# The next head's q projection issued in units inside the current head's gates and inverse

## The edit

The q slab of the next head leaves the window. It is computed one column group (one bank of PSUM) at a time, 24 products each, in banks 7, 5 and 6, and these products are issued in pieces: 36 in the first part of the current head, 30 between the levels of the inverse, and 6 behind it. VectorE empties the three banks one by one. The window then holds three slabs: the scan beside k and v, and beside z the sample scan, the tail, the norm of k and the norm of the output, whose last parts run into the next head. SiLU of z and its product with the scan's output move into the window of the head itself. Some intermediate results use other banks, loads are issued earlier, and the first and the last head have code of their own. The core of the diff (removed lines of the rewritten window functions are left out):

```diff
-    KK_BANK, QK_BANK, VT_BANK = (3, 5, 7), (4, 6, 3), (4, 5, 6)
+    KK_BANK, QK_BANK, VT_BANK, PA_BANK = (3, 5, 3), (4, 6, 4), (5, 6, 3), (4, 3, 4)
+    NEXT_BANK = (7, 5, 6)
+    UNIT = 3 * KC
+
+    def next_q(pe, h, first, last):
+
+        if isinstance(h, int) and h == H - 1:
+            return
+        n = in_slab(h + 1, 0)
+        for i in range(first, last):
+            g, k, t = i // UNIT, i % UNIT // 3, i % 3
+            if i == 0:
+                pe.wait_ge(w_lo.sem, w_lo.at(n.n))
+                pe.wait_ge(a_tc.sem, a_tc.at(h))
+                pe.wait_ge(q_ln.sem, q_ln.at(2 * h + 1, 2))
+                if not isinstance(h, int) or h > 0:
+                    pe.wait_ge(o_ln.sem, o_ln.at(h - 1, 2))
+            elif i % UNIT == 0:
+                pe.wait_ge(d_vk.sem, d_vk.at(h, g))
+            w, x = ((WH, XH), (WH, XL), (WL, XH))[t]
+            mm = nc.tensor.matmul(PS[:, NEXT_BANK[g], 0:WIDTH[g]], w[n.slot][:, k, :], x[:, k, g * GRP:g * GRP + WIDTH[g]],
+                                  start=i % UNIT == 0, stop=i % UNIT == UNIT - 1)
+            if i % UNIT == UNIT - 1:
+                mm.then_inc(a_un.sem if g < 2 else w_used.sem, 1)
 
     def delta_pre_tensor(pe, h):
+        next_q(pe, h, 0, 6)
...
             mm.then_inc(d_pg.sem, 1)
+        next_q(pe, h, 6, 12)
         pe.wait_ge(q_mu.sem, q_mu.at(2 * h + 1))
         for G in range(NG):
+            if G == 1 and not (isinstance(h, int) and h == 0):
+                pe.wait_ge(o_ln.sem, o_ln.at(h - 1, 3))
             if G == 2:
-                pe.wait_ge(d_lt.sem, d_lt.at(h, 1))
+                next_q(pe, h, 12, 18)
+                pe.wait_ge(d_lt.sem, d_lt.at(h, 2))
             for other, bank in ((1, KK_BANK[G]), (0, QK_BANK[G])):
                 for x in range(3):
                     c = cols(3 * G + x)
                     mm = nc.tensor.matmul(PS[:, bank, cols(x)], QKV[1][:, c], QKV[other][:, c], start=True, stop=True)
             mm.then_inc(d_kk.sem, 1)
-        pe.wait_ge(a_si.sem, a_si.at(4 * h + 2))
+        next_q(pe, h, 18, 24)
+        pe.wait_ge(a_si.sem, a_si.at(h))
         for G in range(NG):
             pe.wait_ge(d_ec.sem, d_ec.at(h, G + 1))
-            pe.wait_ge(d_lt.sem, d_lt.at(h, G + 2))
...
             mm.then_inc(d_tk.sem, 1)
+        next_q(pe, h, 24, 36)
...
             for x in range(3):
                 for v in range(2):
                     r = half_rows(v)
-                    mm = nc.tensor.matmul(PS[r, 7 - G % 2, hcols(x)], AT[r, 0, 3 * G + x, :], EYE[r, :],
+                    mm = nc.tensor.matmul(PS[r, PA_BANK[G], hcols(x)], AT[r, 0, 3 * G + x, :], EYE[r, :],
...
@@ -795,6 +846,8 @@
             half(r)
             if r >= 1:
                 join(r - 1)
+            if r % 3 == 2 and r < 15:
+                next_q(pe, h, 36 + 2 * (r - 2), 42 + 2 * (r - 2))
...
+        next_q(pe, h, 66, 72)
 
     def scan_u(pe, h, t):
 
         if t == 0:
             pe.wait_ge(d_tu.sem, d_tu.at(h))
-            pe.wait_ge(d_wc.sem, d_wc.at(h))
         else:
+            if t == 1:
+                pe.wait_ge(d_wc.sem, d_wc.at(h))
...
     def delta_window_tensor(pe, h, g):
 
+        for s in range(1, 4):
             if g is not None:
                 n = in_slab(g, s)
                 pe.wait_ge(w_lo.sem, w_lo.at(n.n))
+            for k in range(KC):
+                if s < 3:
+                    t = 4 * (s - 1) + k // 2
+                    if k % 2 == 0:
+                        scan_u(pe, h, t)
+                    else:
+                        scan_o(pe, h, t)
+                elif k == 0:
+                    scan_sample_u(pe, h)
+                elif k == 1:
+                    scan_sample_o(pe, h)
+                if g is not None:
+                    if s == 2 and 3 <= k < 6:
+                        pe_norm(pe, q_pe, q_sq, q_ln, 2 * g, k - 3)
+                    if s == 3 and k == 2:
+                        tail_tensor(pe, g)
+                    if s == 3 and 2 <= k < 5:
+                        if k == 3:
+                            pe.wait_ge(a_tc.sem, a_tc.at(g))
+                        pe_norm(pe, q_pe, q_sq, q_ln, 2 * g + 1, k - 2)
+                if s == 3 and k == 3:
+                    scan_sample_state(pe, h)
+                if s == 3 and k >= 6:
+                    pe_norm(pe, o_pe, o_sq, o_ln, h, k - 6)
+                if g is not None:
+                    if s == 1 and k == 0:
                         pe.wait_ge(d_wc.sem, d_wc.at(h))
+                    if s > 1 and k == 0:
+                        first_products(pe, n)
                     else:
+                        mm = slab_products(n, 0, XH, XL, [k], KC)
             if g is not None:
                 mm.then_inc(w_used.sem, 1)
+        pe_norm(pe, o_pe, o_sq, o_ln, h, 2)
...
-            if r == 10:
+            if r == 12 and slab is not None:
                 hi_slab(act, slab)
...
     def delta_window_scalar(act, h, g):
+
+        for x in range(4):
+            if x == 1 and g is not None:
+                hi_slab(act, in_slab(g, 2))
+            u_scalar(act, h, x)
+            o_scalar(act, h, x)
+            if x == 2 and g is not None:
+                silu(act, g, 0)
+                exp_ln_set()
+
+        for x in range(4):
+            if x == 1 and g is not None:
+                hi_slab(act, in_slab(g, 3))
+            if x == 2 and g is not None:
+                norm_ln(act, q_pe, q_ln, 2 * g, 0, 1.0)
+            u_scalar(act, h, 4 + x)
+            if x == 2 and g is not None:
+                norm_ln(act, q_pe, q_ln, 2 * g, 1, 1.0)
+            o_scalar(act, h, 4 + x)
+            if x == 0 and g is not None:
+                act.wait_ge(a_si.sem, a_si.at(g, 1))
+                act.wait_ge(d_at.sem, d_at.at(h))
+                act.wait_ge(d_py.sem, d_py.at(h))
+                act.wait_ge(d_pw.sem, d_pw.at(h))
+                norm_square(act, q_sq, QKV[0][:, 0:TP])
+            if x == 2 and g is not None:
+                norm_ln(act, q_pe, q_ln, 2 * g, 2, 1.0)
+        if g is not None:
+            norm_exp(act, q_ln, 2 * g)
+            silu(act, g, 1)
+        silu_z(act, h)
+        exp_ln_set()
+
+        sample_u_t_scalar(act, h)
+        if g is not None:
+            act.wait_ge(a_si.sem, a_si.at(g, 2))
+            norm_square(act, q_sq, QKV[1][:, 0:TP])
+        sample_u_scalar(act, h)
+        if g is not None:
+            hi_slab(act, in_slab(g + 1, 0))
+        o_scalar(act, h, U - 1)
+        if g is not None:
+            tail_scalar(act, g)
+            act.wait_ge(q_mu.sem, q_mu.at(2 * g))
+            for c in range(3):
+                norm_ln(act, q_pe, q_ln, 2 * g + 1, c, 1.0)
+        else:
+            act.wait_ge(d_at.sem, d_at.at(h))
+            act.wait_ge(d_py.sem, d_py.at(h))
+            act.wait_ge(d_pw.sem, d_pw.at(h))
+        act.wait_ge(d_oc.sem, d_oc.at(h))
+        norm_square(act, o_sq, OR[:, :])
+        if g is not None:
+            norm_exp(act, q_ln, 2 * g + 1)
+            silu(act, g, 2)
+            exp_ln_set()
+            act.wait_ge(q_mu.sem, q_mu.at(2 * g + 1))
+        for c in range(3):
+            norm_ln(act, o_pe, o_ln, h, c, 1.0 / DH)
+        norm_exp(act, o_ln, h)
 
...
-                dve.wait_ge(d_ec.sem, d_ec.at(h, r - 3))
+            elif r == 2 and slab is not None:
+                evacuate_q(dve, h + 1, 0)
+            elif r in (5, 8, 11):
+                c = slice((r // 3 - 1) * GW, r // 3 * GW)
+                dve.wait_ge(d_ec.sem, d_ec.at(h, r // 3))
                 nc.vector.tensor_tensor(QD[:, c], QD[:, c], QKV[0][:, c], ALU.mult)
-            elif r == 12:
+            elif r == 14 and slab is not None:
                 lo_slab(dve, slab)
...
+    def evacuate_q(dve, g, b):
+
+        n = in_slab(g, 0).n
+        p, q = RP[0], RS[0]
+        o = TAPS - 1
+        bank = NEXT_BANK[b]
+        if b == 0:
+            dve.wait_ge(a_cv.sem, a_cv.at(3 * g - 1))
+            nc.vector.tensor_copy(q[:, :, 0:o], SCT[:, 0, ds(g, 1), :, :].rearrange("p a b w -> p (a b) w"))
+        if b < 2:
+            dve.wait_ge(a_un.sem, a_un.at(g - 1, b + 1))
+            nc.vector.tensor_tensor(p[:, o + b * GRP:o + (b + 1) * GRP], PS[:, bank, 0:GRP], RSTD[:, b * GRP:(b + 1) * GRP],
+                                    ALU.mult).then_inc(a_ev.sem, 1)
+            return
+        dve.wait_ge(w_used.sem, w_used.at(n))
+        r = SEQ - 2 * GRP
+        nc.vector.tensor_tensor(p[:, o + 2 * GRP:o + SEQ], PS[:, bank, 0:r], RSTD[:, 2 * GRP:SEQ], ALU.mult)
+        nc.vector.tensor_tensor(q[:, :, o:o + NQ], PS[:, bank, r:r + NS].rearrange("p (b q) -> p b q", b=NB),
+                                RSTD[:, SEQ:T].rearrange("p (b q) -> p b q", b=NB), ALU.mult).then_inc(a_ev.sem, 1)
+        dve.wait_ge(a_ev.sem, a_ev.at(n, 3))
+        dve.wait_ge(a_tp.sem, a_tp.at(g - 1))
+        nc.vector.tensor_copy(TAIL[:, 0, 0:o], p[:, SEQ:SEQ + o])
```

(205 more changed lines are left out.)

193 lines of the change are left out of this document (54 added, 139 removed).

## The computation

```python
proj = x @ w_in                                    # q, k, v, z of every head, and the gates
qkv, conv_new = causal_conv(proj[..., :A_CONV_W], conv_buf, conv_w)
qkv = jax.nn.silu(qkv)
...
q = l2norm(...) * A_DK ** -0.5;  k = l2norm(...);  v = ...
o, s_fin = gated_delta_rule(q, k, v, g, beta, s0, chunk)
o = rmsnorm(o, o_norm) * jax.nn.silu(z)
y = o.reshape(bsz, length, A_V_W) @ w_out

def gated_delta_rule(q, k, v, g, beta, s0, chunk):
    ...
    m = jnp.eye(chunk) + lower                     # lower = strict part of decay * k k^T * beta
    sol = lax.linalg.triangular_solve(m, rhs, left_side=True, lower=True, unit_diagonal=True)
    ...
    s_fin, o = lax.scan(step, s0, ...)             # one step per chunk, state carried
```

## The kernel as it stood

| | |
|---|---|
| median of 3 runs | 3514.18 us (3508.65 to 3519.09) |
| span of the profiled execution | 3506.3 us |
| TensorE products busy | 3292.3 us, 94% of the span |
| weight loads of TensorE | 3147.2 us, 90% |
| VectorE busy | 1518.9 us, 43% |
| ScalarE busy | 1131.2 us, 32% |
| GpSimd busy | 611.6 us, 17% |
| DMA queue of the loads and stores | 15.2% of 16 engines' span |

### One profiled run, no edit

The page is one execution under the profiler, slowest core; times in us unless marked ns, Lnnn a source line. Parts: engine busy times, 40 slices in busy tenths (PEclk is TensorE's granted clock), DMA queues, the critical chain, the costliest instruction groups (busy, mean ns, idle before and its releaser), DMA issues. The chain is left out here.

```text
span 3506.3 us, 59936 instructions
## 1 busy us (share of the span) xinstructions
PE 3292.3 (94%) x23951; PEld 3147.2 (90%) x23951; DVE 1518.9 (43%) x2295; ACT 1131.2 (32%) x2096; POOL 611.6 (17%) x421
## 2 busy tenths in 40 slices
PE   5899889888979999999999999999989999999998
PEld 4888878887869999999999888888879999999998
DVE  2545555555537232222224555555557222322222
ACT  3444444445431211111113354444451311111111
POOL 0212221222112311222113000000002311122210
PEclk7999999999979999999999999999999999999999
DMA  2010101011001111111111222222211111111111
GB/s 88 20 38 21 38 26 33 26 33 32 27 20 42 43 43 49 49 43 43 49 43 37 84 64 63 68 60 59 60 32 43 48 43 43 49 49 43 43 48 64
DMA packets 255565, 157.90 MB, mean 45 GB/s; under 512 B 10016, under 2 KB 252082, under 8 KB 255282
## 3 DMA queue, kind: packets, MB, share of 16 engines
q1 hardware_dynamic: 255306, 154.08, 15.2%
HBM read 133.39 MB, written 18.42 MB: 43 GB/s over the span
## 5 line engine op out<-in xcount | busy, mean ns | idle before, releaser
L203 PE MATMUL ps<-x_hi,w_hi 128*128 128x364 f32 (+1 forms) x2304 | 544.3, 344 | 3.6 <-issue 2.6
L203 PE MATMUL ps<-x_lo,w_hi 128*128 128x364 f32 (+1 forms) x2304 | 508.6, 329 | 0.0
L203 PE MATMUL ps<-x_hi,w_lo 128*128 128x364 f32 (+1 forms) x2304 | 507.6, 329 | 0.0
L193 DVE TENSOR_TENSOR w_lo<-w_raw,w_hi 128x1024 fp32r<-128x1024 f32 x200 | 288.4, 1442 | 474.3 <-ACT w_hi L189 474.3
L189 ACT ACTIVATE w_hi<-w_raw 128x1024 fp32r<-128x1024 f32 x200 | 211.7, 1059 | 817.2 <-PE ps L203 593.4
L183 POOL TENSOR_TENSOR w_raw<-w_raw,params 128x1024 f32<-128x1024 f32 x120 | 235.6, 1964 | 1226.1 <-DMA w_raw<-in_w_in_a 451.8
L203 PEld LDWEIGHTS ps<-x_hi,w_hi 128*128 128x128 f32 x2304 | 395.9, 189 | 31.7 <-issue 12.3
L203 PEld LDWEIGHTS ps<-x_lo,w_hi 128*128 128x128 f32 x2304 | 400.2, 189 | 0.0
L203 PEld LDWEIGHTS ps<-x_hi,w_lo 128*128 128x128 f32 x2304 | 400.0, 189 | 0.0
L1636 DVE TENSOR_TENSOR acc<-ps,acc 128x1092 f32<-128x1092 f32 x128 | 165.6, 1294 | 435.4 <-PE ps L203 435.4
L203 PE MATMUL ps<-hidden_hi,w_hi 128*128 128x364 f32 (+1 forms) x1536 | 339.3, 329 | 0.0
(11 more groups left out here) (365 smaller groups left out, 5121.5 us busy)
## 6 DMA issues: line engine op xcount, KB each, us to landing
w_raw<-in_w_up SPq DMA_DIRECT2D x64, 512.0 KB, 3.9
w_raw<-in_w_down SPq DMA_DIRECT2D x64, 512.0 KB, 3.4
w_raw<-in_w_in_a SPq DMA_DIRECT2D x32, 512.0 KB, 4.1
w_raw<-in_w_kv SPq DMA_DIRECT2D x16, 512.0 KB, 3.8
cache_pages<-in_cache_k SPq DMA_DIRECT2D x128, 64.0 KB, 1.9
cache_pages<-in_cache_v SPq DMA_DIRECT2D x128, 64.0 KB, 1.9
x_in<-in_x_prompt SPq DMA_DIRECT2D x8, 512.0 KB, 4.0
state_sample<-in_state_delta SPq DMA_DIRECT2D x8, 512.0 KB, 4.0
```

The lines of the kernel that those rows point to most:

```text
L193: nc.vector.tensor_tensor(WL[s.slot][:, :, :], RAW[s.slot][:, :, :], WH[s.slot][:, :, :].bitcast(F32), ALU.subtract).then_inc(w_lo.sem, 1)
L203: mm = nc.tensor.matmul(PS[:, bank + g, 0:WIDTH[g]], wt, x[:, k, g * GRP:g * GRP + WIDTH[g]], start=(k == 0 and t == 0), stop=(k == chunks ...
```

## Timing with the edit

Change in run time: -1.4%.

The changed kernel takes 3461.52 us (median of four runs, 3455.81 to 3472.12) against 3516.64 us for the kernel before beside it. The ratio is 0.986, with a 95% interval of 0.984 to 0.9879: 1.2 to 1.6% faster.

The account below looks back on a forecast made before the run. TensorE was taken to set the pace, full beside weight slabs but waiting between windows. Net 8 - 2 + 1 = 7 us a head, 49 us over seven heads, of 3514 gave 3466 us; 3436 to 3500 us in eight cases of ten.

Parts of the forecast that it names:

- The gates absorb their share: In the gates, 36 q products of the next head (5.9 us) would fit into 6.6 us of TensorE's waits.
- The inverse absorbs 2 to 3 us and grows by 3.7 us: In the inverse, 30 q products (4.9 us) meet 2 to 3 us of gaps; 3.7 us are added to it.
- The tighter end of the window costs 2 us a head: At the window's end, more work shares one slab and the next q unit waits for the output norm: 2 us a head.
- The clock gives 1 us back: Just behind the gaps, TensorE's clock, 0.66 for 4 us, should stay up: 1 us a head gained.
- The sum: Over a whole head, net 8 - 2 + 1 = 7 us gained, 49 us over seven heads.
- 8 us absorbed: Of the 11.7 us of q products taken out of each window, about 8 us vanish into TensorE's gaps.
- The rival of the forecast: Inverse delayed in full, window end waits 8 us or more a head for norms: about 3525 us; slower given 0.08.

## Looking back

### Why the forecast of 3466 us held, and which of its terms did not

The main cause of the 55 us is that the next head's q products fill the waits of TensorE in the gates. With all 72 products in one lump behind the inverse the kernel took 3495.55 us; with 36 of them put into the gates and the rest left there, 3464.4 us; the change itself took 3461.52 us. So 31 us come with the pieces in the gates. About 17 us were there with the lump already (ratio 0.9951), from the rearranged window and from the lump's own place, which were not tried apart. Nothing that can be measured comes with the pieces between the levels of the inverse. In the eighth head, which has no q products to take in, waits of 2.5, 2.1 and 1.2 us still stand there.

Point by point:

- **The gates absorb their share.** The forecast set 36 products (5.9 us) against 6.6 us of waits. Between the first gate product and the inverse 30 of them, 4.9 us, went in, and that part grew by 0.7 us a head (15.3 to 16.0 us, means of seven heads), part of it at the lower clock behind the loop's return. Right.
- **The inverse absorbs 2 to 3 us and grows by 3.7 us.** It grew by 3.3 us (24.6 to 27.9 us) with 36 products (5.9 us), so the size is right. But it was no reason to put pieces between the levels: with the same 36 products in a lump behind the inverse it took 29.4 us, the windows got shorter by 2.4 us a head, and the whole kernel took the same time. Why the windows got shorter was not tried.
- **The tighter end of the window costs 2 us a head.** Wrong in kind. In the first head, whose window ends with no return of the loop, the window fell from 75.6 to 62.7 us, 12.9 us, while it lost 11.7 us of q and took in six q products (1.0 us) at its end: the rearrangement gained 2.2 us. TensorE's waits for z's emptied banks (10.6 us before), for the squares of a norm (7.5), for the copied w (5.9), for v's emptied banks (5.8) and for GpSimd (3.9) nearly vanished. In the fifth head, whose window ends with a return, it lost 2.9 us.
- **The clock gives 1 us back.** Wrong. The stretch behind the gates' waits that ran at 0.66 in one head runs at 1.00. But the forecast took one head for all seven: in the kernel before, such a stretch in or right behind the gates stands in heads 1 to 3 alone. And a new one appeared: behind the 3.2 us wait between two heads the next 4 us ran at 0.50.
- **What the forecast did not see** is the return of TensorE's loop over the middle heads. In the change TensorE waits 3.2 to 3.5 us at each of four returns, 13.4 us in all, and runs at the lower clock behind it. With the loop written out the change took 3427.76 us, 34 us less (by the traces 31 us of it in the stage); the kernel before with its loop written out took 3517.31 us, no less than with it. With the loop kept, and only the last waiting product issued behind the jump, the change took 3446.38 us and the four waits came to 1.1 us. So the return is exposed because a product that waits for ScalarE stands last in the window. Before, nine products without a wait, and then a wait for z's banks, covered all but about 0.9 us of it.
- **The sum** of 7 us a head came to 6.6 us (116.2 to 109.6), and that it came so close is in part luck. The forecast added 8 us absorbed, 2 us lost in the window and 1 us of clock. Measured, gates and inverse absorbed 6.8 us, and the window lost 0.2 us, returns and their clock included. Without the returns the same change gives 10.3 us a head (741.3 us for seven heads): a loss that was not foreseen took the place of one that was. The rival of the forecast, an inverse delayed in full and 8 us or more of waiting for the norms, did not appear: the first q piece starts without a wait in the heads that follow no return, although it waits for the same norms.

The traces tie the wait to the loading of code. At each of 13 returns (four in the change, four with the last waiting product moved, five in the kernel before) two packets of code are loaded, and the first product behind the jump starts 2.5 to 3.2 us after the first of them starts. That load starts 0.3 to 0.4 us after the end of the last product ahead of the jump in the change, 0.9 to 1.1 us ahead of that end in the kernel before, and 2.3 to 2.4 us ahead of it with the waiting product moved. With the loop written out the same queue carries 70 packets between 130 and 1000 us in place of the change's 78, two less for each return. The Trainium skill, page "Runtime: NRT & Kernel Launch", section "Instruction fetch mechanics", says that a taken branch whose target isn't in the engine's small window of code forces a DMA fetch before execution goes on; the trace agrees. The Trainium skill, page "Advanced Engine Details and Errata", section "Sequencer Loop", says that the sequencer reads instructions ahead into a queue, where they wait; that fits a return hidden while products ahead of it still run. That a product which itself waits keeps the jump from being reached does not follow from it; the runs alone show that.

### What to carry to other kernels

Products without dependents in the near future are worth most where the bound engine waits for a chain of other engines: price the place by the list of waits, and try one lump nearby before cutting work into many pieces. When the waits of a stretch have been filled, look at the loop's return, which was hidden among them: keep a few products without waits between the last wait of the body and the jump, or write the loop out on that engine alone. A change that moves work also moves the last wait of a body; here that cost about a third of what the change could gain (by the traces 26 of 72 us over seven heads).

### What the hardware showed that was not expected

A return of TensorE's loop left it idle for 3.2 to 3.5 us when a waiting product stood last ahead of it, for up to 0.4 us when 18 products without a wait did, and for about 0.9 us more than without the return when nine did and the next head's first product had to wait anyway; in the kernel's time this last could not be measured.

In the change VectorE's subtraction that makes the low part of the next q weights stretches to 5.8 to 5.9 us in five of seven heads; the median over all slabs is 1.22 us, and the longest before was 1.88 us. GpSimd works throughout. VectorE and GpSimd of the change in order of time:

```profile
332.64 1.89 POOL L1472 TENSOR_TENSOR u_by_batch<-u_sample,batch_mask 64x1024 f32<-64x1024 f32 x1 [26.49 <-ACT u_sample L1090]
333.46 5.87 DVE L193 TENSOR_TENSOR w_lo<-w_raw,w_hi 128x1024 fp32r<-128x1024 f32 x1 [1.50 <-ACT w_hi L189]
334.49 1.89 POOL L1476 TENSOR_TENSOR state_sample<-state_sample,sample_decay 128x1024 f32<-128x1024 f32 x1
336.35 1.89 POOL L183 TENSOR_TENSOR w_raw<-w_raw,params 128x1024 f32<-128x1024 f32 x1
```

It ends 1.1 us after the last of three GpSimd operations that follow one another (336.35 + 1.89 = 338.24; 333.46 + 5.87 = 339.33). The Trainium skill, page "SBUF — State Buffer", section "🔬 SBUF: two separate sides", says that the two engines share a pair of ports as an exclusive lock and that the loser blocks; the trace agrees, and shows the loser waiting through three operations, not one. It isn't always so: in the fourth head the subtraction took 2.15 us, and the GpSimd operation beside it 2.87 us in place of 1.89. TensorE's list of waits shows nothing that hangs on it.
